# A hybrid decoder step on one core: the opening, the u panel, the first MLP units and the tail in another order, and the last two output projection panels as seven products

### What is the reference?

```
h = rmsnorm(x); z = h @ w_in          # split into u, v_A, q, k, v, gate_A, gate_B
a = gelu(u) * (tril(W_s) rmsnorm(gelu(v_A)) + b_s)          # per chunk of 128
b = dilated sliding-window attention, 3 groups of 8 heads, QK norm, partial rotary
x += (sigmoid(gate_A) * (a @ w_oa) + sigmoid(gate_B) * (b @ w_ob)) @ w_o
x += relu(rmsnorm(x) @ w_ff1)^2 @ w_ff2                      # 1024 -> 4096 -> 1024
x += sigmoid(rmsnorm(x) @ w_ple_gate) * (p @ w_ple_proj)
```

### Which lines change?

The last two `wo` panels (`MIXED`) become seven-product panels, with buffers of their own; slots 100 to 103 get their own lists on ScalarE and VectorE (`mixed_slot`). Their combined operands are made from `mA`, twice `h`, in slots 96 to 98. The results are added to x with a sign. The squares of blocks 4 to 7 move behind them, and the norm's sum from `pj` unit 3 to 4.

The second u panel is split after unit 60 has been evacuated; the two broadcasts move from slot 59 to slot 60, behind the load, with a semaphore of their own.

Opening: `ident` is loaded by SyncE ahead of the first panel; 3 and 2 busy matmuls for 4 and 5; the first two tiles are scaled in halves and the first panel is split in quarters; panel 1 is split before the sample tokens' operands. MLP: two of the eight `gain_x` go ahead of the second half split, and the first two `combined_hi` and `combined_lo` behind the first hidden unit. Tail: the last block of x gets 0.5 proj early, z becomes 0.5 z proj in one operation, and TensorE sums both by matmuls with the identity; the last store is two of half size.

```diff
+MIXED = [PANELS.index(("wo", 0, i)) for i in (2, 3)]
 def seven(p):
     j, q = divmod(p - P_FF, FF_PANELS)
-    return P_FF <= p < P_PG and q < 4 and (j > 0 or q >= 2)
+    return p in MIXED or P_FF <= p < P_PG and q < 4 and (j > 0 or q >= 2)
...
-    return sub == 0 and (kind in NATURAL or kind == "oa")
+    return sub == 0 and (kind in NATURAL or kind == "oa" or s == UNIT["u", 0])
@@ SyncE
+            sp.dma_start(ident[:], t["c_ident"]).then_inc(ident_in, 16)
             load_panel(0)
...
+                    if p == MIXED[1]:
+                        sp.wait_ge(xc_summed, 4)
...
-                if s == 59:
-                    sp.dma_start(gv_b[:], ...).then_inc(const2_in, 16)
-                    sp.dma_start(bs_b[:], ...).then_inc(const2_in, 16)
+                if s == 60:
+                    sp.dma_start(gv_b[:], ...).then_inc(gates_in, 16)
+                    sp.dma_start(bs_b[:], ...).then_inc(gates_in, 16)
@@ ScalarE
+            def mixed_slot(s):
+                p = UNITS[s][0]
+                if s == first_unit(MIXED[0]):
+                    part(p, 0)
+                    one_hi(p + 1)
+                    raw_hi(p + 1, 1)
+                    part(p, 1)
+                    part(p, 2)
+                elif s == first_unit(MIXED[0]) + 1:
+                    sums_hi(p + 1, 1, 1)
+                    sums_hi(p + 1, 0, 2)
+                    part(p, 3)
+                elif s == first_unit(MIXED[1]):
+                    part(p, 0)
+                    raw_hi(p + 1, 0)
+                    part(p, 1)
+                    part(p, 2)
+                    square_x(4, 4, zc(UNIT["wo", 4]))
+                    square_x(5, 5, zc(UNIT["wo", 5]))
+                else:
+                    raw_hi(p + 1, 1)
+                    part(p, 3)
...
             first_hi(0)
-            tile_hi(0)
+            tile_half_hi(0, 0)
             first_hi(1)
+            tile_half_hi(0, 1)
+            first_hi(2)
+            first_hi(3)
             tile_hi(1)
...
             tile_hi(3)
+            split_hi(1, 1, None)
...
+                if s == UNIT["wo", 0]:
+                    mixed_hi(0)
+                    mixed_hi(1)
+                if s == UNIT["wo", 1]:
+                    one_hi(MIXED[0])
+                    mixed_hi(2)
                 evacuate(s)
...
                 if not after:
                     raw_hi(p + 1, 0)
+                if p == P_FF:
+                    gain_x(0)
+                    gain_x(1)
...
-                    for k in range(KD):
+                    for k in range(2, KD):
                         gain_x(k)
-                    combined_hi(0)
-                    combined_hi(1)
                 for sub in range(2):
+                    if p == P_FF and sub:
+                        combined_hi(0)
+                        combined_hi(1)
@@ TensorE
-            busy(4)
+            busy(3)
...
-            busy(5)
+            busy(2)
...
-            y_transposes(KD - 1)
+            last_sums()
+            def last_sums():
+                m = KD - 1
+                n, r = TINDEX[("y", m)], (zc(U_PG + m) - 1) % 2
+                pe.wait_ge(t_out, n)
+                pe.wait_ge(y_based, 1)
+                pe.wait_ge(y_nat, m)
+                for half in range(2):
+                    blocks = [(psT[:, (n + half) % 2, 128 * a:128 * a + 128], slice(128 * a, 128 * a + 128)) for a in (2 * half, 2 * half + 1)]
+                    if half:
+                        blocks.insert(0, (psO[0:NS, 0:128], slice(SEQ, NT)))
+                    early = blocks[:-1]
+                    for out, cols in early:
+                        nc.tensor.matmul(out, xT[:, m, cols], ident[:], start=True, stop=False)
+                    pe.wait_ge(half_x, half + 1)
+                    for out, cols in early:
+                        nc.tensor.matmul(out, z[:, r, cols], ident[:], start=False, stop=True)
+                    out, cols = blocks[-1]
+                    nc.tensor.matmul(out, xT[:, m, cols], ident[:], start=True, stop=False)
+                    last = nc.tensor.matmul(out, z[:, r, cols], ident[:], start=False, stop=True)
+                    last.then_inc(t_ready if half else y_half, 1)
@@ VectorE
+                if s == UNIT["wo", 0]:
+                    combine_mixed(0)
+                    combine_mixed(1)
+                    mixed_lo(0)
+                    mixed_lo(1)
+                if s == UNIT["wo", 1]:
+                    combine_mixed(2)
+                    mixed_lo(2)
+                    combine_mixed(3)
+                    one_lo(MIXED[0])
...
-                link(vec.scalar_tensor_tensor(out=z[:, r, cols], in0=z[:, r, cols], scalar=1.0, in1=proj[:, m, cols], op0=ALU.add,
-                                              op1=ALU.mult))
-                vec.scalar_tensor_tensor(out=xT[:, m, cols], in0=z[:, r, cols], scalar=0.5, in1=xT[:, m, cols], op0=ALU.mult,
-                                         op1=ALU.add).then_inc(half_x, 1)
+                vec.scalar_tensor_tensor(out=z[:, r, cols], in0=z[:, r, cols], scalar=0.5, in1=proj[:, m, cols], op0=ALU.mult,
+                                         op1=ALU.mult).then_inc(half_x, 1)
```

More of the change, by code:

```diff
@@ L1380, in unit, with pair_free, product @@
                         last = block_unit(r, n, 128 * sub, 2, b2, pT_hi, pT_lo, split=split)
+            def pair_free(u):
+                if UNITS[min(u, U_FF - 1)][0] == MIXED[0]:
+                    pe.wait_ge(o_out, len(PIECES))
+                    pe.wait_ge(t_out, TINDEX[("ps",)] + 1)
+                elif u < U_FF:
+                    pe.wait_ge(unit_out, u - 3)
+                elif pair_before(u) is not None:
+                    pe.wait_ge(unit_out, pair_before(u) + 1)
+            def product(p, name, bank, w, x, start):
+                for k in range(4):
+                    for wx, xx in ((0, 0), (0, 1), (1, 0)):
+                        last = nc.tensor.matmul(bank[:, 0:HALF], w[wx][:, k], x[xx][:, k], start=start and k == 0 and wx == xx,
+                                                stop=k == 3 and wx == 1, skip_group_check=True)
+                last.then_inc(unit_ready, 1)
@@ new lines, in seven_products @@
+            def seven_products(p):
+                n, u, s = SEVENS.index(p), first_unit(p), PAIRS[p]
+                (A, C), (Dd, B) = (banks(u)[:, 0], banks(u)[:, 1]), (banks(u + 1)[:, 0], banks(u + 1)[:, 1])
+                one = one_place(p)
+                bd, yu, wv = [[[block_of(w_pair(x, s + y), m) for x in (w_hi, w_lo)] for m in range(2)] for y in range(3)]
+                first, second = slice(0, HALF), slice(HALF, NT)
+                x11, x21, x22 = [[x[:, k:k + 4, cols] for x in (h_hi, h_lo)] for k, cols in ((0, first), (4, first), (4, second))]
+                t1, t2, t3, t4 = [[tc_hi[x], tc_lo[x]] if p in MIXED else [xc_hi[x], xc_lo[x]] for x in range(4)]
+                pe.wait_ge(w_lo_done, SPLITS[p] + 1)
+                pair_free(u + 1)
+                product(p, "p1", B, one, x11, True)
+                pe.wait_ge(w_lo_done, SPLITS[p] + 2)
+                pair_free(u)
+                product(p, "p2", A, bd[0], x21, True)
+                pe.wait_ge(w_lo_done, SPLITS[p] + 3)
+                if n in (0, len(MIXED)):
+                    pe.wait_ge(xc_lo_done, 4 if n == 0 else 8)
+                product(p, "p5", C, yu[1], t1, True)
+                pe.wait_ge(w_lo_done, SPLITS[p] + 4)
+                pe.wait_ge(part_out, 4 * n + 1)
+                product(p, "p6", B, wv[0], t2, False)
+                product(p, "p4", Dd, bd[1], t4, True)
+                pe.wait_ge(part_out, 4 * n + 2)
+                product(p, "p3", C, yu[0], x22, False)
+                pe.wait_ge(part_out, 4 * n + 3)
+                product(p, "p7", B, wv[1], t3, False)
@@ L1398, in x_transposes @@
                     for half in range(2):
+                        if a < 2:
+                            pe.wait_ge(x_scaled if half else x_half, a + 1)
                         for k in range(4):
```

317 lines of the change are left out of this document (204 added, 113 removed).

### Where does the old version spend its time?

How to read it: one execution, slowest core, us unless ns; L and a number is a source line. 1 busy time by engine, 2 the same in 40 slices (tenths; PEclk the granted TensorE clock), 3 DMA queues, 4 the chain that set the end, 5 groups by cost and what they waited for, 6 DMA issues and landing times.

```text
span 1033.4 us, 20851 instructions
## 1 busy us (share of the span) xinstructions
PE 1019.3 (99%) x8301; PEld 1005.4 (97%) x8302; DVE 773.2 (75%) x1002; ACT 518.3 (50%) x1253; POOL 240.7 (23%) x381
## 2 busy tenths in 40 slices
PE   9999999999999989999999999999999999999997
PEld 8999999999999989999999989999999999999997
DVE  6679888988999688999673378657846875786553
ACT  6772788559835574352364486314512531453332
POOL 1441233122322003958201210001000100103300
PEclk9999999999999999999999999999999999999999
DMA  6557555777687755776833346645754674573512
GB/s 187 202 184 234 197 178 202 234 235 211 231 246 211 212 200 166 224 217 177 287 126 122 123 143 226 210 153 173 263 196 141 212 246 152 173 254 131 167 49 87
DMA packets 131636, 195.89 MB, mean 190 GB/s; under 512 B 32322, under 2 KB 109474, under 8 KB 129748
## 3 DMA queue, kind: packets, MB, share of 16 engines
q1 hardware_dynamic: 107616, 125.51, 38.3%
q0 software_dynamic: 10560, 63.28, 18.2%
q10 hardware_dynamic: 13364, 5.77, 2.0%
HBM read 185.55 MB, written 62.00 MB: 240 GB/s over the span
## 4 chain that ended last, share of the span: by engine, by line
PE 72%; DVE 11%; ACT 5%; DMA 4%; issue 4%; POOL 3%; SPq 2%; ACTq 0%; DVEq 0%
PE gm L1341 28%; PE gm L1595 7%; PE gm L1315 4%; PE gm L1316 4%; PE gm L1317 4%; PE psSO L1595 4%; PE psT L1595 3%; PE psSO L1643 2%; PE psSO L1341 2%; PE psT L1341 2%; PE psT L1643 2%; POOL kv L2352 2%; DVE kv L1940 2%; DVE acc L1946 2%; DVE w_lo L1700 1%
## 5 line engine op out<-in xcount | busy, mean ns | idle before, releaser
L1315 PE MATMUL gm<-w_hi,h_hi 128*128 128x256 f32 x640 | 186.9, 292 | 1.1 <-ACT z L840 0.5
L1316 PE MATMUL gm<-w_hi,h_lo 128*128 128x256 f32 x640 | 180.6, 282 | 0.0
L1317 PE MATMUL gm<-w_lo,h_hi 128*128 128x256 f32 x640 | 179.9, 281 | 0.0
L1341 PE MATMUL gm<-h_hi,w_hi 128*128 128x272 f32 x624 | 132.6, 294 | 4.1 <-ACT z L847 2.8
L1341 PE MATMUL gm<-h_hi,w_lo 128*128 128x272 f32 x624 | 129.6, 289 | 0.0
L1341 PE MATMUL gm<-h_lo,w_hi 128*128 128x272 f32 x624 | 129.2, 289 | 0.0
L1315 PEld LDWEIGHTS gm<-w_hi,h_hi 128*128 128x128 f32 x640 | 120.6, 188 | 3.5 <-issue 1.0
L1317 PEld LDWEIGHTS gm<-w_lo,h_hi 128*128 128x128 f32 x640 | 121.0, 189 | 0.0
L1316 PEld LDWEIGHTS gm<-w_hi,h_lo 128*128 128x128 f32 x640 | 120.5, 188 | 0.0
L2341 POOL DMA_DIRECT2D out_kvs<-in_cache_kv_w x64 | 35.0, 546 | 345.3 <-PE gm L1341 122.8
L1700 DVE TENSOR_TENSOR w_lo<-w_raw,w_hi 128x1024 fp32r<-128x1024 f32 x76 | 90.6, 1228 | 25.4 <-ACT w_hi L750 24.8
(11 more groups left out here) (372 smaller groups left out, 2649.0 us busy)
## 6 DMA issues: line engine op xcount, KB each, us to landing
out_kvs<-in_cache_kv_w POOLq DMA_DIRECT2D x64, 510.0 KB, 4.7
w_raw<-in_w_in SPq DMA_DIRECT2D x60, 512.0 KB, 6.1
w_raw<-in_w_ff SPq DMA_DIRECT2D x36, 512.0 KB, 5.4
kv<-in_cache_kv_w SPq DMA_DIRECT2D x128, 128.0 KB
kv<-in_cache_kv_w SPq DMA_DIRECT2D x64, 256.0 KB
out_kvs<-in_cache_kv_w POOLq DMA_DIRECT2D x32, 508.0 KB, 5.3
w_more<-in_w_ff SPq DMA_DIRECT2D x26, 512.0 KB, 5.7
kv<-in_cache_kv_w POOLq DMA_DIRECT2D x128, 64.0 KB, 3.3
```

Of the source, the lines that this page charges most:

```text
L1315: nc.tensor.matmul(out, lh, wh, start=k == 0, stop=False)
L1316: nc.tensor.matmul(out, ll, wh, start=False, stop=False)
L1317: last = nc.tensor.matmul(out, lh, wl, start=False, stop=k == KD - 1)
L1341: last = nc.tensor.matmul(pair[:, half, 0:HALF], w, x[:, k0 + k, half * HALF:(half + 1) * HALF], start=first, stop=end)
```

### How long did it take before?

| | us |
|---|---|
| median of 3 runs | 1032.64 |
| lowest, highest | 1032.61, 1039.87 |
| the profiled execution, its own time | 1035.18 |
| its span, first instruction to last | 1033.4 |
| TensorE busy in the span | 1019.3 (99%) |
| VectorE busy | 773.2 (75%) |
| ScalarE busy | 518.3 (50%) |
| GpSimd busy | 240.7 (23%) |

### What was predicted before the run?

TensorE, busy for 99% of the span, was taken as the bound. Opening -1.4, u -4.6, given back +0.6, panels -2.7, MLP -0.8, tail +1.1 sum to -7.8: 1032.64 to 1024.8 us, range 1021.5 to 1029.0.

### Faster or slower?

New time over old: 0.9916, so faster.

| | before | after |
|---|---|---|
| median, runs side by side (6 each) | 1035.46 (1032.61 to 1039.87) | 1027.67 (1026.39 to 1028.77) |
| profiled execution, its own time | 1035.18 | 1027.86 |
| its span | 1033.4 | 1026.0 |

The ratio is 0.9916, with a 95% interval of 0.9892 to 0.9940: some 0.8% faster. The forecast was 1024.8 from a median of 1032.64 over three runs; over six, the kernel before stands at 1035.46, so the time missed the forecast by 2.9 and nearly all of that is the base. The medians differ by 7.8, the spans by 7.3; the forecast's sum was 7.8.

What follows compares the result with a forecast made beforehand.

Steps and rivals of the forecast that it cites:

- u panel: Second u panel: TensorE's 2.8 us wait, restart and 1.6 us of low clock go; -4.6 us, bounds 1.3 and 4.9.
- rival D: Opening: with fewer busy matmuls the clock rises 3 us later, opening becomes +0.6, time 1026.8; chance 0.06.
- Opening: Start through panel 1: earlier transposes and unit 0, stop before panel 1 gone; -1.4 us, bounds -0.5 (slower) and 2.0.
- Given back: After the u panel: cache chunks load at their own pace, so +0.6 us is lost again, bounds 0 and 3.0.
- Rival A: u panel: VectorE holds the gain, only 1.6 of 4.6 us stay; total -5.4, time 1027.2; chance 0.13.
- Seven-product panels: Last two wo panels: 2.9 us fewer matmuls, 0.2 lost waiting; -2.7 us, bounds 2.9 and 1.0.
- pj: pj units after the wo panels: two more squares cost 0.2 against a 0.24 us stop already there; 0.
- First MLP units: First MLP panels: the 1.4 us stall goes, the next grows from 0.3 to 0.9; -0.8 us, bounds 0.3 and 1.7.
- Tail: End of kernel: TensorE's sums wait for block 6's copy, smaller store gains 0.2; +1.1 us, bounds -0.7 and +1.8.
- B: Whole kernel: all fits, nothing given back, tail 0; -10.8 us, time 1021.8; chance 0.14.
- E: Slots 96 to 102: combined operands take ScalarE and VectorE past TensorE, slower; +7 us, 1040; chance 0.04.
- C: u panel: queued cache chunks hold the load until 360, only the copy is freed; -4.5 us, 1028.1; chance 0.07.

Runs made afterwards that it cites:

- tail_free: Changed kernel with the last sums for the second half of the tokens in banks the gate unit before left free; span 1026.0 to 1024.6 us.
- best2: best with one cache chunk moved behind the second u panel's load, and p's low part ahead of the weight sums; median 1024.46 us, ratio to before 0.9869.
- x_split: Changed kernel with only the first quarter of x's reload ahead of the second ob panel's load, the rest behind; median 1028.17 us, ratio to before 0.9923.
- no_mixed: Changed kernel without seven-product wo panels, their squares, first MLP panel split and norm's sum back where they were; span 1026.9 us.
- tail_transposed: Changed kernel with the last block summed by VectorE and only transposed by TensorE, copies and stores still in halves; span 1027.6 us.
- busy5: Changed kernel with five busy matmuls in place of three ahead of the gain's spreading; span 1026.3 us.
- tail_before: Changed kernel with the tail as it was before, all else kept; span 1029.4 us.
- copy_first: Kernel before with only the second u panel's split moved behind unit 60's copy; span 1034.8 us.
- both_u: Kernel before with both u panel edits: broadcasts behind the second u panel's load, its split behind unit 60's copy; span 1033.1 us.
- load_first: Kernel before with only the two broadcasts moved behind the second u panel's load; span 1043.8 us.
- best: Changed kernel with x_split's and tail_transposed's edits, weight sums ahead, and stores of blocks 4 and 5, and 6, apart; median 1025.43 us, ratio to before 0.9908.

### Why was the prediction right, point by point?

The sum was right to 0.5 us of the span (7.8 and 7.3), its terms less so, and that the sum came so near is in part luck: 0.8 too much at the panels and 0.4 at the u panel stand against 1.1 too little at the MLP. Two sums of the prediction are slightly off: the tail's own terms (1.4 - 0.2 - 0.2) give 1.0, not 1.1, and in rival D 25 x 0.1 is 2.5, which makes the opening +1.1, not +0.6.

- **Opening, -1.4 forecast; -0.9 to panel 1 in this execution, -1.2 by 343.** The stop before panel 1 went (0.7). The first half won 0.2 to 0.3, not 0.75. TensorE's first steps after:
```profile
7.20 1.94 PE L1559 MATMUL psT<-ident,xn 128*128 128x128 f32 x8
...
10.74 0.58 PE L1424 MATMUL gm<-w_hi,h_hi 128*128 128x256 f32 x1
```
Sixteen transposes and six matmuls went at 0.213, where before the pace had doubled at 9.7. That is rival D's sign, but D is the smaller part of it. In four other executions of the new opening the pace had doubled by 10 (`tail_free`, `best2`, `x_split`, `no_mixed`), and at 27 us they are only 0.2 to 0.5 ahead: in three of them TensorE waits for VectorE instead, 0.3 to 0.4 on `h_lo`, and in all four 0.2 on `w_lo`. The step that failed in the sum is the start of VectorE's chain: its low parts begin at 9.2 to 9.4, not at 8.95, and unit 0 at 10.5 to 10.7, not at 10.3. When the pace doubles is chance, not the change: see the last section. Ten executions with the new opening are 0.8 ahead of before's profile at panel 1, the four with the old one (that profile among them) 0.7 behind it on average. By these means the new opening is worth 1.5, near the 1.4, though the four alone spread over 1.5; the one profile of before had a good start.
- **u panel, -4.6; -4.2 here, -4.85 in five other executions, 2.0 to 4.3 in the remaining five with both edits.** The size was right for a good landing, the reason half. ScalarE's timeline after:
```profile
355.14 0.59 ACT L880 COPY z<-gm 128x544 f32<-128x544 f32 x1
...
357.88 1.04 ACT L785 CAST w_hi<-w_raw 128x1024 fp32r<-128x1024 f32 x1 [2.15 <-DMA w_raw<-in_w_in]
```
```profile
357.00:362.00 5.00, 5.00 (x41) 4.75 (x39) 3.07 (x4) 3.79 (x8) 0.00 (x0) 1.00 0.59 207
```
The copy is out before the split, and the clock stays at 2.4 GHz. The step that failed is the landing: "at 356.5", from the 7.4 us of a broadcast. The load took 11.8 from its issue (346.08), with 1.5 MB of chunks issued ahead of it, and landed at 359.3 in before's time, 2.8 later than taken. The nearer row was at hand: before's own load, issued at 350.51 and taken up at 360.95, had needed 10.4 at most. The term held all the same because the copy no longer waited behind the split.
- **Given back, +0.6; +1.0 from 372 to 511.** As forecast, at a chunk's own pace. VectorE:
```profile
490.76 1.23 DVE L2130 TENSOR_TENSOR kv<-kv,sc 128x1024 f32<-128x1024 f32 x1 [1.11 <-DMA kv<-in_cache_kv_w]
```
It was 5.3 ahead of before until here and 4.4 after this wait, and TensorE meets its low part at 494.5. Other executions gave back 0.1 to 0.8. Rival A (3.0) did not come. What I had not seen is the ob panel at 515, which costs more than this, and before as well as after.
- **Seven-product panels, -2.7; -1.9.** The 84 matmuls were right, the overlap on ScalarE and VectorE wasn't. The chain after (start, us, what):
```profile
563.10 1.06 ACT w_hi L790
564.16 0.02 issue
564.19 0.55 DVE w_lo L1848
...
573.67 10.57 PE gm L1505 x84
```
The first panel took 11.60 (561.91 to 573.51), 1.0 more than the second. I had the second pair at 568.5 of before's time, 564.1 here; it was there at 565.4, because the weight sums, behind an addition and a low part, ended 1.25 late. The bound of 1.0 named this slip. That it is the sums' place shows in `best2`: with them ahead, and its waits mended, the panels won 2.38.
- **`pj`, 0; 0.** From 584.08 to 600.56, as before.
- **First MLP units, -0.8; -1.9, beyond the bound of 1.7.** The stall went; the next one, said to grow to 0.9, vanished.
```profile
602.28 3.94 ACT L1282 ACTIVATE x_gain<-xT,gcol 128x544 f32<-128x544 f32 x6
```
```profile
626.24 1.22 DVE L1848 TENSOR_TENSOR w_lo<-w_raw,w_hi 128x1024 fp32r<-128x1024 f32 x1 [0.21 <-ACT w_hi L790]
```
The gains start 7.05 earlier than before and two of them are done already; the third pair is 8.3 earlier, 2.0 beyond the 6.3 of the panel's own start. I had moved VectorE's chain by 2.8, less than TensorE's 3.4; it moved more than TensorE.
- **Tail, +1.1; +0.9.** TensorE and ScalarE after:
```profile
1020.14 0.49 PE L1727 MATMUL psT<-ident,xT 128*128 128x128 f32 x2 [1.07 <-ACT xn L1249]
```
```profile
1019.52 0.57 ACT L1249 COPY xn<-psT 128x512 f32<-128x512 f32 x1
...
1023.29 0.37 ACT L1258 COPY xn<-psT 128x256 f32<-128x256 f32 x1 [1.58 <-PE psT L1733]
```
The restart on block 6 came exactly where forecast (1020.09 and 8.21 of lead are 1028.30). The 20 instructions took 3.15 to the copy, not 2.4, so the copy is 2.2 later, not 1.4; the store gave back 1.1 (3.0 to 1.9), not 0.2. Two errors that cancelled. The second was one of mechanism: the sizes alone gave tenths, by the rows and by the page that the prediction cites; what the late copy gained is that the store of 768 KB was nearly over (`tail_transposed`: same size, 3.3).

None of B to E came as a whole; D's late doubling did come, at little cost. A and C each came in small: VectorE's low part at 494 is A's sign, and the load was later than I took it.

### What carries over to other kernels?

When a panel comes late, list what was issued ahead of it in the same queue, in bytes: here the loads behind 2 MB of x and 1.5 MB of cache chunks were the late ones, and with part of these moved behind them they landed sooner; the two broadcasts cost the time in which SyncE issued them. Take the way of a transfer from its own row, not from a smaller neighbour's. When two instructions stand in a bad order behind a late transfer, try order and transfer together before either is called useless. And judge an edit of 1 us by its stage in several profiled executions, not by one span; a reference execution can be a lucky one.

### What did the runs show of the hardware?

- Transfers of one size land at very different times, and what was issued ahead is a part of it: 128 KB in 1.9 or 3.3 us, 512 KB in 6.6 or 12.2.
- TensorE's pace doubled between 9.1 and 12.4 us over the study's 14 executions, though in all of them it began at 1.6 and, after one pause, worked on from 4.1 to 4.3. By opening the means are alike (10.6 new, 10.6 old). In `busy5`, two busy matmuls more, it was 12.4. The page "TensorE: Matmul & The Clock Gate" of the Trainium skill (Part 1) says the warm-up's end differs from run to run; the rows agree, but over 3.3 us, a wider range than the half microsecond either way that it gives.
- The same wait may or may not bring the low clock. Behind waits of 2.8 (before), 2.5 (`tail_before`) and 1.8 us (`tail_transposed`) TensorE lost some 1.7 us more at 1.2 GHz; behind 2.4 (`copy_first`) and 1.7 (`busy5`, `both_u`) the granted clock stayed at 1.00.
- fp32 sums with the identity: 20 instructions in 3.15 us, 0.16 each, where short groups and two waits break them up; the 0.12 that I took is their rate only in a long row.
- A stop at 345 us behind ScalarE's `prob` (waits of 0.3 to 0.9 us there, 0.4 to 2.4 lost in all with its neighbours) came in five of these executions (`x_split`, `load_first`, `copy_first`, `best`, `best2`) and not in others. What makes it late was not tried.
